# Two transformer blocks on one core: the opening (norm gains, first weight splits, first products) and the turn between branch and output products laid out anew

### What does this kernel compute?

```python
def rmsnorm(x, g):
    xf = x.astype(jnp.float32)
    var = jnp.mean(xf * xf, axis=-1, keepdims=True)
    return (xf * lax.rsqrt(var + EPS) * g.astype(jnp.float32)).astype(x.dtype)

def mixer_sublayer(x, ln1_g, w_in, w_branch_sb, w_branch_hg, hg_norm_g, lb, w_out):
    h = rmsnorm(x, ln1_g)                      # x: 1 x 256 x 1024
    proj = h @ w_in                            # 1024 x 5632
    ...
    q_sb, k_sb, v_sb, q_hg, f_hg, i_hg, g_hg, gate_sb, gate_hg = jnp.split(proj, splits, axis=-1)
    ...
    f = lb + (1.0 - lb) * jax.nn.sigmoid(f_hg.astype(f32))
    ...
    merged = (jax.nn.sigmoid(gate_sb) * (y_sb @ w_branch_sb)
              + jax.nn.sigmoid(gate_hg) * (y_hg @ w_branch_hg))
    return x + merged @ w_out
```

### What does the change do?

Only the row of the first gain is loaded by ScalarE's queue, and its eight columns are transposed by themselves ahead of the x transposes; the other 13 transfers of rows go to the weight queue ahead of the fourth unit, and their transpose follows the second unit. ScalarE calls Sqrt once at its start. Units 0 and 1 are formed by a new `high_first`: all high by high products, then low rows by high weights, then high rows by low weights, each waiting for what it needs. Four products that nobody reads stand ahead of them. The splits of units 0 to 3, the pieces of `h_hi` and `h_lo` and the lower-bound step are interleaved in another order. At the branch turn, the transposes of the first half of `tok` stand inside the last branch unit, behind its second k, the low split of `U_OUT` stands ahead of the first merge, and the first half of `h_lo` ahead of the second merge; `U_OUT` waits for `h_lo` piece by piece.

```diff
@@ -432,8 +432,17 @@
             u = U_IN
             for name in IN_ORDER:
                 for kh in range(2):
-                    if u == 2:
-                        sp.wait_ge(rows_in, 16 * 14)
+                    if u == 3:
+                        for row, r0, n in (("ln2_g", ROW_LN2, 8), ("ffn1_norm_2", ROW_FFN1, 8), ("mix_norm_2", ROW_MIX, 8),
+                                           ("ffn2_norm_2", ROW_FFN2, 8), ("hg_norm_g", ROW_HGN, 4), ("hg_lb_logits", ROW_LB, 8)):
+                            sp.dma_start(rows[r0:r0 + n, :], a[row].rearrange("a (b p) -> (a b) p", p=P)).then_inc(rows_in, 16)
+                        sp.dma_start(rows[ROW_FG:ROW_FG + 8, :], a["final_g"].rearrange("(b p) -> b p", p=P)).then_inc(rows_in, 16)
+                        for row, r in (("q_norm_a_2", ROW_QA), ("k_norm_a_2", ROW_KA), ("q_norm_b_2", ROW_QB), ("k_norm_b_2", ROW_KB)):
+                            sp.dma_start(rows[r:r + 1, :].rearrange("o (c d) -> o c d", c=2),
+                                         a[row].unsqueeze(1).broadcast_to([1, 2, DH])).then_inc(rows_in, 16)
+                        sp.dma_start(rows[ROW_B1:ROW_B1 + 2, :], a["cmp_b1_2"][0]).then_inc(rows_in, 16)
+                        sp.dma_start(rows[ROW_POS:ROW_POS + 2 * PAIRS, :],
+                                     a["cmp_pos_2"][0].rearrange("k (pp two) d -> (k pp) (two d)", two=2)).then_inc(rows_in, 16)
                     load(u, unit_src(w_in, 512 * kh, IN_COLS[name]))
                     u += 1
                     if u == RAW:
@@ -516,17 +525,7 @@
         def _(act):
             chain = Chain(act, act_seq)
             act.dma_start(dense[:, :, :], dense_dram).then_inc(const_in, 16)
-            per_row = [("ln1_g", ROW_LN1, 8), ("ln2_g", ROW_LN2, 8), ("ffn1_norm_2", ROW_FFN1, 8), ("mix_norm_2", ROW_MIX, 8),
-                       ("ffn2_norm_2", ROW_FFN2, 8), ("hg_norm_g", ROW_HGN, 4), ("hg_lb_logits", ROW_LB, 8)]
-            for name, r0, n in per_row:
-                act.dma_start(rows[r0:r0 + n, :], a[name].rearrange("a (b p) -> (a b) p", p=P)).then_inc(rows_in, 16)
-            act.dma_start(rows[ROW_FG:ROW_FG + 8, :], a["final_g"].rearrange("(b p) -> b p", p=P)).then_inc(rows_in, 16)
-            for name, r in (("q_norm_a_2", ROW_QA), ("k_norm_a_2", ROW_KA), ("q_norm_b_2", ROW_QB), ("k_norm_b_2", ROW_KB)):
-                act.dma_start(rows[r:r + 1, :].rearrange("o (c d) -> o c d", c=2),
-                              a[name].unsqueeze(1).broadcast_to([1, 2, DH])).then_inc(rows_in, 16)
-            act.dma_start(rows[ROW_B1:ROW_B1 + 2, :], a["cmp_b1_2"][0]).then_inc(rows_in, 16)
-            act.dma_start(rows[ROW_POS:ROW_POS + 2 * PAIRS, :],
-                          a["cmp_pos_2"][0].rearrange("k (pp two) d -> (k pp) (two d)", two=2)).then_inc(rows_in, 16)
+            act.dma_start(rows[ROW_LN1:ROW_LN1 + 8, :], a["ln1_g"].rearrange("a (b p) -> (a b) p", p=P)).then_inc(gain_in, 16)

             def split_hi(u, i=None):

@@ -559,14 +558,15 @@
                     ins.then_inc(hT_hi, 1)


+            act.wait_ge(eps_set, 1)
+            chain(act.activation(small[:, 105:106], sc[:, 0:1], ACT.Sqrt))
+            act.wait_ge(cols_ready, 1)
+            transposed_hi(0, ROW_LN1, steps=(0, 1))
             split_hi(0)
-            act.wait_ge(cols_ready, 1)
-            transposed_hi(0, ROW_LN1)
+            transposed_hi(0, ROW_LN1, steps=(2, 3))
             split_hi(1)
+            split_hi(2)
             rms(0)
-
-            act.wait_ge(lb_diff, 1)
-            act.activation(small[:, 8:16], small[:, 0:8], ACT.Exp).then_inc(lb_exp, 1)

             def leave_proj(g):

@@ -581,7 +581,11 @@
                     ins = act.activation(dst[:, tt, :], ps[:, b0 + tt, :], func, scale=post[:, tt:tt + 1])
                 ins.then_inc(proj_out, 1)

-            for g in range(3):
+            split_hi(3)
+            leave_proj(0)
+            act.wait_ge(lb_diff, 1)
+            act.activation(small[:, 8:16], small[:, 0:8], ACT.Exp).then_inc(lb_exp, 1)
+            for g in (1, 2):
                 split_hi(2 * g + 2)
                 split_hi(2 * g + 3)
                 leave_proj(g)
@@ -1005,29 +1009,33 @@
             dve.wait_ge(x_in, 16)
             x_final()
             dve.wait_ge(cols_T, 1)
-            dve.tensor_copy(cols[:, 0:N_ROWS], ps[:, 7, 0:N_ROWS]).then_inc(cols_ready, 1)
+            dve.tensor_copy(cols[:, 0:8], ps[:, 4, 0:8]).then_inc(cols_ready, 1)
+            dve.wait_ge(cols_ready, 1)
+            transposed_lo(0, ROW_LN1, steps=(0, 1))
             split_lo(0)
-            transposed_lo(0, ROW_LN1)
+            transposed_lo(0, ROW_LN1, steps=(2, 3))
             split_lo(1)
             post_rms(0)
+            split_lo(2)
             dve.wait_ge(const_in, 16)
             for par in range(2):
                 dve.tensor_reduce(half_rows[:, par:par + 1], ident[:, par * DH:(par + 1) * DH], AX, ALU.add).then_inc(half_set, 1)
             dve.tensor_tensor(fold, ident[:, 0:SLOTS], ident[:, SLOTS:P], ALU.add).then_inc(fold_set, 1)

-            dve.wait_ge(cols_ready, 1)
+            dve.wait_ge(cols_T, 2)
+            dve.tensor_copy(cols[:, 8:N_ROWS], ps[:, 5, 8:N_ROWS]).then_inc(cols_ready, 1)
+            dve.wait_ge(cols_ready, 2)
             l0, l1 = cols[:, ROW_LB:ROW_LB + 4], cols[:, ROW_LB + 4:ROW_LB + 8]
             chain(dve.tensor_tensor(small[:, 16:20], l0, l1, ALU.max))
             dve.tensor_tensor(small[:, 0:4], l0, small[:, 16:20], ALU.subtract)
             dve.tensor_tensor(small[:, 4:8], l1, small[:, 16:20], ALU.subtract).then_inc(lb_diff, 1)
+            split_lo(3)
             dve.wait_ge(lb_exp, 1)
             chain(dve.tensor_tensor(small[:, 20:24], small[:, 8:12], small[:, 12:16], ALU.add))
             chain(dve.reciprocal(small[:, 24:28], small[:, 20:24]))
             chain(dve.tensor_tensor(small[:, 28:32], small[:, 8:12], small[:, 24:28], ALU.mult))
             dve.tensor_scalar(small[:, 32:36], small[:, 28:32], -1.0, 1.0, ALU.mult, ALU.add).then_inc(lb_ready, 1)

-            split_lo(2)
-            split_lo(3)
             dve.wait_ge(bias_done, 1)
             dve.tensor_copy(bias_out[0:HEADS], ps[0:HEADS, 4:6, 0:REL_W]).then_inc(bias_sb, 1)
             split_lo(4)
@@ -1171,11 +1179,11 @@
                 cs = slice(512 * half, 512 * half + 512)
                 dve.tensor_tensor(tok[:, :, cs], tok[:, :, cs], merged_part[half], ALU.add).then_inc(tok_ready, 1)

+            split_lo(U_OUT)
             merge(0)
             merged(0)
-            split_lo(U_OUT)
+            transposed_lo(1, banks=(6, 7, 0, 1), steps=(0, 1))
             merge(1)
-            transposed_lo(1, banks=(6, 7, 0, 1), steps=(0, 1))
             merged(1)
             split_lo(U_OUT + 1)
             split_lo(U_OUT + 2)
@@ -1817,11 +1825,6 @@
                             ins = pe.transpose(ps[:, banks[b], c0:c0 + P], src[:, tt, k * P:(k + 1) * P], turn)
                     ins.then_inc(xT_ready, 1)

-            def transpose_tok(t):
-
-                pe.wait_ge(tok_ready, 2 * (t + 1))
-                transpose_cols(x if t in (0, 3) else tok, ident, range(4))
-
             def product(out, hi, lo, w_h, w_l, first, last):

                 pe.matmul(out, hi, w_h, start=first, stop=False)
@@ -1854,11 +1857,25 @@
                     i = pe.matmul(ps[0:HEADS, 4 + n, 0:REL_W], tbl[:, n * HEADS:(n + 1) * HEADS], onehot[0:33, n], start=True, stop=True)
                 i.then_inc(bias_done, 1)

-            transpose_tok(0)
-            pe.wait_ge(rows_in, 16 * 14)
-            pe.transpose(ps[:, 7, 0:N_ROWS], rows[:, :], ident[0:N_ROWS, 0:N_ROWS]).then_inc(cols_T, 1)
-            pe.wait_ge(hT_lo, 4)
-            pe.wait_ge(cols_ready, 1)
+            pe.wait_ge(gain_in, 16)
+            pe.transpose(ps[:, 4, 0:8], rows[0:8, :], ident[0:8, 0:8]).then_inc(cols_T, 1)
+            pe.wait_ge(x_in, 16)
+            transpose_cols(x, ident, range(4))
+
+            def high_first(u, k0, first, last, rows):
+
+                pe.wait_ge(hi_ready, u + 1)
+                for part, (turned, w, lhs) in enumerate(((hT_hi, w_hi, h_hi), (hT_lo, w_hi, h_lo), (hT_lo, w_lo, h_hi))):
+                    if part == 2:
+                        pe.wait_ge(lo_ready, u + 1)
+                    for k in range(4):
+                        if k % 2 == 0:
+                            pe.wait_ge(turned, rows + k // 2)
+                        wc = slice(k * 512, k * 512 + 512)
+                        for tt in range(TT):
+                            ins = pe.matmul(ps[:, IN_BANK[IN_ORDER[0]] + tt, :], lhs[:, k0 + k, tt * P:(tt + 1) * P], w[:, u % SPLIT, wc],
+                                            start=first and part == 0 and k == 0, stop=last and part == 2 and k == 3)
+                ins.then_inc(unit_used, 1)

             def in_unit(u, inside=None):

@@ -1918,9 +1935,15 @@
                     i = pe.matmul(ps[r, 3, 384:512], v_sb[:, 1, hc], w[:, S:S + P], start=False, stop=True, skip_group_check=True)
```

(29 more changed lines are left out.)

### What does the profiler show before the change?

How to read it: one execution, slowest core, us unless ns; L and a number is a source line. 1 busy time by engine, 2 the same in 40 slices (tenths; PEclk the granted TensorE clock), 3 DMA queues, 4 the chain that set the end, 5 groups by cost and what they waited for, 6 DMA issues and landing times.

```text
span 1069.8 us, 13623 instructions
## 1 busy us (share of the span) xinstructions
PE 1012.7 (95%) x5232; PEld 843.5 (79%) x5232; DVE 732.3 (68%) x812; ACT 609.9 (57%) x694; POOL 52.3 (5%) x47
## 2 busy tenths in 40 slices
PE   4999999997899999999889999999999898999998
PEld 3788788876688888877677888897878687888887
DVE  4534685677899999999955565566577756555654
ACT  5475523536899999988754334436464435444341
POOL 0001462002000000000000000000000000000000
PEclk8999999998999999999989999999899999999999
DMA  8733434462799999999945565783520044665521
GB/s 293 274 102 118 148 128 138 132 206 72 267 367 387 387 386 386 386 386 386 386 164 175 192 194 198 228 285 120 195 79 2 1 157 151 202 196 176 180 76 40
DMA packets 117022, 223.30 MB, mean 209 GB/s; under 512 B 6426, under 2 KB 12713, under 8 KB 116970
## 3 DMA queue, kind: packets, MB, share of 16 engines
q1 hardware_dynamic: 116254, 221.03, 60.0%
q0 software_dynamic: 384, 1.24, 0.3%
q10 hardware_dynamic: 332, 0.31, 0.1%
HBM read 221.49 MB, written 1.07 MB: 208 GB/s over the span
## 4 chain that ended last, share of the span: by engine, by line
PE 78%; DVE 9%; DMA 6%; ACT 4%; issue 2%; ACTq 1%; DVEq 0%; SPq 0%
PE ps L1827 18%; PE ps L1828 18%; PE ps L1829 18%; PE ps L2102 5%; PE ps L2103 5%; DMA w_raw<-in_w_exp_gate 4%; DVE w_lo L961 4%; ACT w_hi L538 2%; PE ps L2126 2%; PE ps L2143 1%; PE ps L2356 1%; PE ps L1973 1%; DMA w_raw<-in_w_exp_down 1%; PE ps L2057 1%; DVE h_lo L988 1%
## 5 line engine op out<-in xcount | busy, mean ns | idle before, releaser
L961 DVE TENSOR_TENSOR w_lo<-w_raw,w_hi 128x2048 fp32r<-128x2048 f32 x204 | 464.5, 2288 | 148.3 <-ACT w_hi L538 144.8
L538 ACT ACTIVATE w_hi<-w_raw 128x2048 fp32r<-128x2048 f32 x204 | 390.9, 1917 | 218.6 <-PE ps L1829 201.3
L1827 PE MATMUL ps<-w_hi,h_hi 128*128 128x512 f32 (+1 forms) x720 | 281.6, 391 | 17.3 <-DVE h_lo L988 12.4
L1828 PE MATMUL ps<-w_lo,h_hi 128*128 128x512 f32 (+1 forms) x720 | 276.6, 384 | 0.0
L1829 PE MATMUL ps<-w_hi,h_lo 128*128 128x512 f32 (+1 forms) x720 | 276.3, 384 | 0.0
L1827 PEld LDWEIGHTS ps<-w_hi,h_hi 128*128 128x128 f32 x720 | 137.2, 191 | 47.0 <-issue 11.7
L1829 PEld LDWEIGHTS ps<-w_hi,h_lo 128*128 128x128 f32 x720 | 137.3, 191 | 26.9
L1828 PEld LDWEIGHTS ps<-w_lo,h_hi 128*128 128x128 f32 x720 | 137.4, 191 | 24.8
L1827 PE MATMUL ps<-w_hi,aT_hi 128*128 128x512 f32 x176 | 68.9, 391 | 0.0
L1829 PE MATMUL ps<-w_hi,aT_lo 128*128 128x512 f32 x176 | 68.5, 389 | 0.0
L1828 PE MATMUL ps<-w_lo,aT_hi 128*128 128x512 f32 x176 | 68.5, 389 | 0.0
(11 more groups left out here) (342 smaller groups left out, 1244.1 us busy)
## 6 DMA issues: line engine op xcount, KB each, us to landing
w_raw<-in_ffn_w_in SPq DMA_DIRECT2D x44, 1024.0 KB, 5.2
w_raw<-in_w_exp_gate SPq DMA_DIRECT2D x32, 1024.0 KB, 10.4
w_raw<-in_w_exp_up SPq DMA_DIRECT2D x32, 1024.0 KB, 9.5
w_raw<-in_w_exp_down SPq DMA_DIRECT2D x32, 1024.0 KB, 10.4
w_raw<-in_w_in SPq DMA_DIRECT2D x22, 1024.0 KB, 5.7
w_raw<-in_ffn_w_out SPq DMA_DIRECT2D x22, 1024.0 KB, 5.0
w_raw<-in_w_mix_in SPq DMA_DIRECT2D x8, 1024.0 KB, 6.1
w_raw<-in_w_out SPq DMA_DIRECT2D x4, 1024.0 KB, 5.1
```

The source lines that it names most:

```text
L538: act.activation(w_hi[:, u % SPLIT, :], w_raw[:, u % RAW, :], ACT.Copy).then_inc(hi_ready, 1)
L961: dve.tensor_tensor(w_lo[:, u % SPLIT, :], w_raw[:, u % RAW, :], w_hi[:, u % SPLIT, :], ALU.subtract).then_inc(lo_ready, 1)
L1827: pe.matmul(out, hi, w_h, start=first, stop=False)
L1828: pe.matmul(out, hi, w_l, start=False, stop=False)
```

### What were the times without the change?

| | |
|---|---|
| time, median of 3 | 1070.89 us (1069.89 to 1078.48) |
| the profiled execution | 1071.84 us, span 1069.8 us |
| PE busy | 1012.7 us, 95% of the span |
| PEld busy | 843.5 us, 79% |
| DVE busy | 732.3 us, 68% |
| ACT busy | 609.9 us, 57% |
| HBM | 208 GB/s over the span |
| chain that ended last | PE 78%, DVE 9%, DMA 6%, ACT 4%, issue 2% |

### What did the forecast say?

The prediction took the kernel to be bound by TensorE almost everywhere after its opening. It summed 7.5 us from the opening (6.1, plus 1.6 less 0.2) and 1.9 from the branch turn to 9.4: 1061.5 us, range 1057.5 to 1067.0.

### Faster or slower?

Run time went down by 1.1%.

The changed kernel took 1060.60 us (median of 4, 1060.32 to 1065.37); the kernel before, run beside it, 1074.68 us (median of 4, 1069.89 to 1080.66). The ratio is 0.989, 95% interval 0.9855 to 0.9926: 8 to 16 us less. The four executions of the kernel before lie in two pairs (1069.89 and 1070.89, 1078.48 and 1080.66), so a difference of medians depends on which of them came; 23 later executions had a median of 1072.03. The steps are therefore counted between the two traces. The profiled execution of the changed kernel took 1060.70 us with a span of 1058.7 us, against 1069.8 before: 11.1 us less. The two slice lines of the page (busy tenths of PE, granted clock in tenths) show where PE fills up: the first slice goes from 4 to 7.

What follows compares the result with a forecast made beforehand.

Steps and rivals of the forecast that it cites:

- The start of the products: Opening: TensorE starts unit 0 near 12.3 us instead of 18.38, 6.1 us earlier, as only the ln1 row must be there.
- the low parts in time: Opening: the low parts are needed only after eight or sixteen products, when VectorE should have them; no separate size.
- the clock's term: Opening: of the 14 slow products' 2.7 us, 1.6 come back, less 0.2 for the second column transpose.
- the second case: Opening: the clock's 5.9 us count from the filler products only, and nearly nothing of the 2.7 us comes back.
- the first case: Opening: the clock's 5.9 us count from the transposes, it rises near 13 us, and about 2.3 us come back.
- The branch turn: At about 220.8 to 223.53 us: transposes inside the previous unit and h_lo before the second merge remove 1.9 us idle.
- the weight queue with 13 row transfers ahead of the fourth load might stall units 3 to 5: Around unit 3: TensorE idles some 12 us more, giving 1075 us; the chance of slower was 0.05.
- every microsecond won early reaches the end: From 24.3 us on: TensorE hardly stops, so what it starts earlier should reach the end; some may be lost.

### Why was the prediction right, and which step was off?

The forecast was 1061.5 us, 9.4 less than before, 7.5 from the opening and 1.9 from the branch turn. Measured were 1060.6 us, and 11.1 us less in the spans of the two profiled executions, 8.9 from the opening and 2.1 from the turn. That the time came within 0.9 us of the forecast is in part luck: the saving was forecast 1.7 us too small, and the forecast started from a median of 1070.89 us, where the traced execution of the kernel before took 1071.84 and 23 later ones had a median of 1072.03.

**The main cause** is that TensorE's first useful product no longer waits for gains of later layers. Before, the eight gain columns of the first norm came from one transpose of all rows, behind 14 small transfers, at 12.4 us; `h_hi`, `h_lo` and with them the first product (18.38 us) stood behind it. After the change the first product starts at 12.08 us. With only the rows put back to the front (their transfers ahead of the gain's transpose, and the third weight load waiting for them, as before) and everything else of the change kept, the opening ended 5.4 us later and the kernel took 1067.0 us instead of 1060.6. The rest is the order of the first products: with the old order (each tile's three products together, so that the first product waits for the low split) and the gain row early, the opening ended 6.0 us earlier than before the change instead of 8.9; with the new order and the rows late, 3.5 us earlier.

**The start of the products, forecast 6.1 us earlier: right.** It was 6.3. The chain that the prediction laid out, gain row, `h_hi` behind each bank, high split of unit 0 as its data lands at about 9.5 us, was the one in the trace (split from 9.43, ready at 11.34).

**That VectorE would have the low parts in time: right.** TensorE had no idle time from 12.4 to 24.3 us (11.90 of 11.90 us busy). The order of products that makes this possible is worth 3.0 us in the opening: with the old order TensorE waited 2.66 us for the first low split, and its first six products then ran at 1.2 GHz.

**The step that was off is the size of the clock's term.** In the kernel before, 14 products ran at half speed ahead of the rise, 2.7 us more than at full speed. The prediction had two cases: if the transposes count as work, the clock rises near 13 us and 2.3 of the 2.7 us come back; if only the four filler products count (products whose result nobody reads, ahead of the first unit), nearly nothing does. It took 1.6 us between them, less 0.2 for the second column transpose. (By its own figures the second case is worth more than nothing: a rise 5.9 us behind the fillers' start at 10.6 leaves about ten of the 14 slow, so some 0.8 us come back.) From the first product to the end of unit 2 the kernel before took 19.48 us and the changed one 16.88, that column transpose (0.09 us on the chain) included: 2.6 us, where 1.4 net was forecast. Two products were still slow, as the clock rose at about 12.7 us: the 48 products of the first two units took 11.28 us, against 10.89 with twelve fillers instead of four, where all ran at full speed. That is the first case, nearly to the number.

Part of the 2.6 us is chance, though. The opening of the kernel before, traced once more in the kernel that has only the new branch turn, took 18.44 us for the same products, 1.0 less; against that execution the term is 1.6 us, close to the forecast. Nor can the fillers' share be read from one trace: without them TensorE stood still for 1.0 us, nine to ten products ran at half speed, and the opening ended 1.2 us later.

**The branch turn, forecast 1.9 us: right to 0.2.** Before, TensorE stood still at the turn and its first product behind took 0.50 us instead of 0.23:

```profile
223.53 0.50 PE L1827 MATMUL ps<-w_hi,h_hi 128*128 128x512 f32 x1 [1.89 <-DVE h_lo L986]
```

In the changed kernel the transposes stand inside the last branch unit, the first half of `h_lo` comes ahead of the second merge, and TensorE goes on without a gap (busy 14.30 of 14.30 us from 204.00 to 218.30). With the turn undone the last x transposes of the first block came 2.05 us later in a kernel otherwise the same; put alone into the kernel before, it made that stretch 2.13 us shorter, and the kernel's time 0.9972 of before (interval 0.9944 to 1.0000, so on the whole time it stands just at the edge of the noise; the same trace had also won 1.0 us in its opening by the clock).

**That the weight queue with 13 row transfers ahead of the fourth load might stall units 3 to 5: it did not.** The fourth load was issued at 11.19 us and its split began at 18.99, not held up by data; from 24.3 to 60 us TensorE was busy for all 35.7 us, in both kernels.

**That every microsecond won early reaches the end: not in every execution.** Between the last x transposes of the first block and the first scatter of the experts, TensorE waits for the routing; its clock falls to 1.2 GHz there, and in six of the eight traces it falls again 24 to 31 us later. That stretch took 49.9 to 53.2 us in eight kernels whose code is the same in it, with 223 or 224 matmuls in each trace; DVE's busy time stayed within 43.1 to 43.4 us, while PE's went from 39.3 us at a mean clock of 0.90 to 43.7 at 0.81. The two stretches behind it hardly differed: 266.7 to 268.0 and 505.4 to 505.5 us. In the two executions that the result is read from, it happened to be the same, 51.7 and 51.9 us, so the lead of 11.0 us went through; with the turn undone it took 50.0 us and hid the turn's 2.0 us entirely. The old turn is not what makes it short: with the new turn and the old order of the first products it took 49.9 us as well. Nor did a plain delay bring it: with eight more fillers it began at 235.6 us and took 52.2. But the two short ones began at 236.2 and 237.1 us, and one trace of each kernel does not exclude that the moment of arrival decides more finely than that.

The traces show that the clock is what differs. Why it fell in one execution and not in another is open: all eight traces have a wait of TensorE for ScalarE of 2.35 or 2.36 us there, and the second fall came in it or at most 2.2 us behind it in six of them, while in two (the turn undone; the old order of products) the clock stayed at full speed. In favour of a phase that is not the kernel's speak two pairs. The opening of the kernel before, instruction for instruction the same and starting its products at 18.38 and 18.42 us, reached full speed at 24.5 us in one execution and at 22.3 in another, and ended 1.0 us apart. And up to the end of the four fillers the changed kernel and the one with the old order of products have the same instructions, yet the fillers took 2.06 us in one and 1.17 in the other. The Trainium skill, "TensorE: Matmul & The Clock Gate", section "What's actually happening", says of the window of the monitor behind the clock that it "doesn't reset when your kernel starts"; the first pair agrees with that, with 2.2 us between the two rises.

Not tried alone: the ScalarE table loaded in its idle time. Before, it took 1.28 us at 17.87 us, ahead of the root mean square, which no product waited for; the trace gives no sign that it was on the path.

### What carries over to other kernels?

When the first product waits for a gathered batch of small constants, cut out the one that it needs and let the rest follow; and order the first products by which operand is ready (here high parts first), so that TensorE starts behind the first split and not the last. A wait of TensorE among its first products can cost twice: the time itself, and slow products behind it (1.7 and 1.2 us with the old order of products). Filling such a wait with products that nobody reads is worth a try; its gain here, 1.2 us in one trace, is not shown beyond chance. When variants differ by 2 us in a kernel with a stretch in which TensorE idles, compare marks ahead of and behind that stretch, with its granted clock, before crediting or blaming the edit: a whole step can vanish or double there.

### What did the runs show of the hardware that was not expected?

- From TensorE's start to full speed it took 6.0 and 6.1 us in two traces (6.7 to 12.7 us in the changed kernel, 18.4 to 24.5 in the one before) and 3.9 us in another with the same instructions as the latter (18.4 to 22.3); with the old order of products the fillers already ran at full speed, 3.2 us after the transposes began.
- The clock rose behind transposes alone: with the old order of products nothing but the small column transpose and 16 transposes of x (0.23 us each, 0.11 at full speed) ran from 6.6 to 10.0 us, and the products right behind them ran at full speed. In the kernel before, the same 16 transposes ran slow from 7.07 to 10.72 us; the granted clock was 1.00 from 10.9 to 14.2 us and 0.50 from 14.3 to 18.3, while TensorE waited for its first product.
- With the old order of products TensorE then waited 2.66 us, and the granted clock was back at 0.50 behind it: six products at 0.43 us followed. The wait of 2.35 us behind the routing, the same in all eight traces, cost the clock in six and left it in two (for example a fall behind 268.1 us in the changed kernel, none behind 269.2 us with the turn undone).
